# PEER's gathers dealt differently over the mixers: the latent tails' second halves over two expert iterations, the context call over its whole pass

## The chip, the cores and the metric

The kernel runs on one core of one Trainium2 chip. The metric is the device time of one execution in microseconds (us), lower being better. A core has five engines with an instruction stream each: TensorE (PE, matmuls; its weight loads are PEld), VectorE (DVE), ScalarE (ACT), GpSimd (POOL) and SyncE (SP). Each works through its own stream in order; between streams there are only semaphores. Sixteen DMA engines move the data, and here POOL issues all table gathers and SP all weight loads.

## The reference, cut to what matters

Two layers work on 512 latent tokens and 256 context tokens of width 1024, in float32. A layer first mixes tokens and then runs the PEER expert step. The parts that the change touches are the second projection of the query and the experts:

```python
q = (xb @ wq).reshape(-1, PEER_HEADS, 2, half)            # 128 tokens, 8 heads, 2 halves of the key
s = jnp.einsum('nhcd,ckd->nhck', q, keys32)                # 16 rows of 128 scores for each token
sv, si = lax.top_k(s, PEER_TOPK)
cand = sv[:, :, 0, :, None] + sv[:, :, 1, None, :]         # 16 x 16 candidates for each head
cv, ci = lax.top_k(cand.reshape(cand.shape[:2] + (-1,)), PEER_TOPK)
expert = i1 * PEER_KEYS + i2                               # 8 x 16 = 128 experts for each token
u_sel = jnp.take(u, expert, axis=0)
v_sel = jnp.take(v, expert, axis=0)
act = jax.nn.gelu(jnp.einsum('nd,nhkd->nhk', xb, u_sel), approximate=False)
return jnp.einsum('nhk,nhkd->nd', (gate * act), v_sel)
```

Both layers do it for the four latent blocks of 128 tokens, the first layer also for the two context blocks: ten blocks, each with 128 gathers of 128 rows of `u` and as many of `v`.

## The kernel before, in words

There are four mixer passes, in this order: `c0` (context, layer 0), `l0` (latents, layer 0), `c1` and `l1` of layer 1. A pass that has an output ends in two *tails*, one for each half of its tokens (256): `merge` (64 matmul groups of gate and branch, each with its own weights), `outp` (output projection, residual, second norm, transposes) and `query` (16 chunks of the projection to `wq`, then the key scores). So `tail(L0, 1)` is the second half's tail of `l0`.

There are three PEER *calls*: `PC0` with the two context blocks (iterations `it` 0 and 1), `PL0` with the four latent blocks of layer 0 (2 to 5), `PL1` with those of layer 1 (6 to 9). An iteration has 128 slots, a slot being one expert of all 128 tokens. In slot `n` POOL gathers the `u` rows of block `it` (line 3083), DVE multiplies and sums them (a *dot*, line 2251); in the same slots of the next iteration POOL gathers the block's `v` rows and PE adds them up (a *v_sum*, line 1311: four matmuls). So a call runs one iteration with `u` alone, then iterations with `u` and `v`, and one with `v` alone. Gathered rows land in row buffers: 8 where only `u` is gathered, 4 for `u` and 4 for `v` in `PC0`, and 8 and 6 in the latent calls, whose six extra buffers lie where the tail's work lies. POOL therefore waits, before the second iteration of a latent call, for the end of `query1` on PE, DVE and ACT. A gather into a buffer waits for the dot or v_sum that read it last, and POOL's stream alternates `u` and `v`, so one held gather holds all that follow.

A block is *routed* (searched) before its `u` gathers. Its scores come from the query. For the first block of a call they stay in the buffer `SCO`, and DVE searches them within `query0` as they come (`top_keys` and `candidates`, two heads for each group of four score rows). The other three blocks' scores are copied to other places, stored to HBM, read back by ACT into `SCO` (`scores_in`) one iteration ahead, and searched in pieces between the dots of that iteration (`route_part`).

The order on every engine is written by `side_by_side(win, main, side, steps, share)` (line 734). Every unit of the main work (a pass or a tail) has a cost, and after each unit so many side steps follow that the dealt steps keep pace with the cost passed: all `steps` are dealt when `share` of the cost is past. A call has 4 steps (`ROUTE`: the routing of its first block) and 128 for each iteration. Before, the windows are: `l0` with 4 + 3 x 128 steps of `PC0` at share 0.9; `t0` = `tail(L0, 1)` with 4 + 128 steps of `PL0`; `c1` with the next 3 x 128; `o1` (the opening of `l1`) with the last 128; the rest of `l1` alone; `t1` = `tail(L1, 1)` with 4 + 128 steps of `PL1`; then `PL1`'s other four iterations alone.

Of the kernel before, what the change touches and what calls it, by code (L numbers as in the profile page):

```python
# [23 lines left out]
HEADS, TOPK, KEYS = 8, 16, 128  # L24
# [91 lines left out]

def gather_tables():

    buffer, before = {}, {}
    for call in (PC0, PL0, PL1):  # L120
        last, reader = call.first + len(call.blocks) - 1, {}
        for it in range(call.first, last + 2):
            if it == call.first:
                u_ring, v_ring = range(8), ()
            elif it == last + 1:
                u_ring, v_ring = (), range(8 if call is PC0 else 14)
# [4 lines left out]
            for n in range(SLOTS):  # L131
                for kind, ring, i, step in (("u", u_ring, it, "dot"), ("v", v_ring, it - 1, "v_summed")):
                    if call.first <= i <= last:
                        x = ring[n % len(ring)] if len(ring) in (4, 8, 14) else ring[((it - call.first) * SLOTS + n) % 6]
                        buffer[kind, i, n], before[kind, i, n] = x, reader.get(x)
                        reader[x] = (step, i, n)
# [4 lines left out]
ROUTE = 4  # L141
# [159 lines left out]
def query_units(p, f):  # L301

    order = []
# [51 lines left out]
def build(nc, ins, out, known):  # L355
    ctx = ExitStack()
    with ctx:
# [208 lines left out]
        def score_work(x):  # L566

            if x == 0:
                return SCO.rearrange("p (g c t) -> p g c t", g=4, c=2)
            if x == 2:  # L570
                return ODD[:, 0:8, 1, :].rearrange("p (g c) t -> p g c t", g=4)
# [185 lines left out]
        def _(eng):  # L757
# [541 lines left out]
            def peer(call):  # L1299
# [15 lines left out]

                for s in range(ROUTE):
                    yield 0.1
                last = call.first + len(call.blocks) - 1
                for it in range(call.first, last + 2):
                    for n in range(SLOTS):  # L1320
                        if it > call.first:
                            v_sum(it - 1, n)
                        if n == 40 and it == call.first:
                            turned(pr, ("idxT", it), G["i2"], ("experts", it), 0)
                        if n == (HEADS - 1) * TOPK and it + 1 <= last:
                            turned(pr, ("idxT", it + 1), G["i2"], ("experts", it + 1), 0)
                        if n == SLOTS - 1 and it <= last:
                            turned(pr, ("wT", it), G["w"], ("weighed", it, HEADS - 1), P)
                        yield 0.5
# [49 lines left out]
            side_by_side("l0", mixer(L0), side, ROUTE + 3 * SLOTS, 0.9, costs)  # L1379
# [5 lines left out]
            side_by_side("t0", tail(L0, 1), side, ROUTE + SLOTS, 1.0, costs)  # L1385
            fl.marks[("cost", "t0")] = costs
            costs = []
            side_by_side("c1", mixer(C1), side, 3 * SLOTS, 1.0, costs)
# [12 lines left out]
            side_by_side("t1", tail(L1, 1), side, ROUTE + SLOTS, 1.0, costs)  # L1401
# [8 lines left out]
        def _(eng):  # L1410
# [754 lines left out]
            def query(p, f):  # L2165
                mn.stage((f"query{f}", p.name))
                G = peer_work(CALLS[p.name])
                for what, *n in query_units(p, f):
# [5 lines left out]
                    if what == "score" and n[0] == 0:  # L2174
                        eng.wait_ge(*at("scored", p.name, blocks_of(p)[0], n[1]))
# [3 lines left out]
                        fl.mark(("first_routed", p.name), mn.sem)  # L2179
# [3 lines left out]
            def peer(call):  # L2183
# [45 lines left out]
                first, scored_in = call.first, {c.name: pn for pn, c in CALLS.items()}[call.name]  # L2229
                for s in range(ROUTE):  # L2230
                    if s == 0:
                        eng.wait_ge(*at("first_routed", scored_in))
                        centre(pr, G, first)
                        pick_keys(pr, G, 0)
                    if s == 1:
# [1023 lines left out]
```

## Time and profile before

| | us |
|---|---|
| median of 3 runs | 6269.62 (6269.35 to 6273.7) |
| the profiled execution | 6288.95 |
| its span | 6287.1 |

Busy in that span: PE 4122.0 us (66%), DVE 3228.1 us (51%), POOL 2808.9 us (45%), ACT 706.8 us (11%). The DMA engines moved 1739.24 MB. The page cuts the span into 40 equal slices; a digit is the busy share in tenths, and 9 is 90% or more. From the first and last dot and v_sum the stages are read: `PC0` runs from 728 to 1895 us, `t0` with `PL0`'s first dots to 2350, `PL0` ends at 3730, `t1` with `PL1`'s first dots spans 4625 to 4948, and `PL1` alone runs from there to 6267.

### The profile page before, as it was taken

The page shows a single profiled execution, that of the slowest core. Times are in us where ns is not written, and L with a number is a line of the kernel's source. Part 1 is how long each engine was busy: PE and PEld are TensorE (multiplying, and loading weights), DVE is VectorE, ACT ScalarE, POOL GpSimd, SP SyncE. Part 2 cuts the span into 40 slices and gives each one's busy share as a digit, 9 for nine tenths or more (in the row PEclk, how much of TensorE's full clock was granted, in tenths as well). Part 3 has the DMA queues.
Part 4 walks back from the last instruction along what each step waited for, and adds up shares of the span by engine and source line. Part 5 has one row for each costly group of instructions (what it writes and reads, how often), then busy time and mean ns, then how long its engine had stood idle before and what let it go on. Part 6 is the DMA issues. An engine that isn't in the chain of part 4 may idle for free.

```text
span 6287.1 us, 65210 instructions
## 1 busy us (share of the span) xinstructions
PE 4122.0 (66%) x23760; PEld 2531.3 (40%) x23760; DVE 3228.1 (51%) x7726; ACT 706.8 (11%) x1568; POOL 2808.9 (45%) x2606
## 2 busy tenths in 40 slices
PE   5889766777998874544443578888977533333346
PEld 4777544335567662221110234557766400000012
DVE  3522797566525865656544216443278564654420
ACT  1221112114011010000000001233100000000000
POOL 0000144665330446777777640000024677777775
PEclk8999887878999986665555788999989755555557
DMA  6645566987885999999999971112569999999999
GB/s 221 211 154 171 181 231 212 338 321 274 275 294 171 336 338 338 368 340 370 359 378 364 360 281 43 51 47 81 164 237 327 347 357 366 372 358 367 366 366 331
DMA packets 721231, 1739.24 MB, mean 277 GB/s; under 512 B 88912, under 2 KB 371408, under 8 KB 719248
## 3 DMA queue, kind: packets, MB, share of 16 engines
q0 software_dynamic: 380032, 1384.49, 59.6%
q1 hardware_dynamic: 314896, 304.03, 15.5%
q10 hardware_dynamic: 25984, 46.56, 2.1%
q8 instruction: 189, 3.10, 0.2%
q14 instruction: 130, 1.06, 0.0%
HBM read 1706.98 MB, written 27.89 MB: 276 GB/s over the span
## 4 chain that ended last, share of the span: by engine, by line
PE 30%; issue 17%; DMA 13%; POOL 12%; DVE 9%; ACT 2%; another core or an unknown queue 1%; SPq 0%; POOLq 0%; ACTq 0%; DVEq 0%
POOL arena L3083 12%; DMA arena<-in_peer_v,arena 7%; PE bank L1218 7%; PE bank L1311 6%; PE bank L793 4%; DMA arena<-in_peer_u,arena 4%; PE bank L1272 3%; PE bank L1224 3%; DVE arena L2251 2%; PE bank L1173 1%; DMA arena<-in_w_in 1%; PE bank L875 1%; PE bank L804 1%; DMA arena<-x_rows 0%
## 5 line engine op out<-in xcount | busy, mean ns | idle before, releaser
L3083 POOL DMA_INDIRECT arena<-in_peer_u,arena x1280 | 1421.9, 1111 | 2243.1 <-DVE arena L2161 1056.4
L1311 PE MATMUL bank<-arena 128*32 128x256 f32 x10240 | 1209.7, 543 | 1480.1 <-DMA arena<-in_peer_v,arena 1217.4
L2251 DVE CUSTOM_DVE_ANT_0 arena<-arena 128x1024 f32<-128x1024 f32 x1280 | 1541.0, 1223 | 1027.2 <-DMA arena<-in_peer_u,arena 926.1
L3083 POOL DMA_INDIRECT arena<-in_peer_v,arena x1280 | 1360.3, 1063 | 793.9 <-issue 317.5
L1311 PEld LDWEIGHTS bank<-arena 128*32 128x32 f32 x10240 | 313.2, 131 | 2329.4 <-DMA arena<-in_peer_v,arena 1754.7
L1218 PE MATMUL bank<-arena 128*128 128x256 f32 x2560 | 612.4, 394 | 92.3 <-issue 60.2
L793 PE MATMUL bank<-arena 128*128 128x512 f32 (+1 forms) x1600 | 638.8, 553 | 37.9 <-issue 26.1
L1218 PEld LDWEIGHTS bank<-arena 128*128 128x128 f32 x2560 | 500.7, 198 | 186.8 <-issue 104.5
L793 PEld LDWEIGHTS bank<-arena 128*128 128x128 f32 x1600 | 320.9, 207 | 308.1 <-issue 288.4
L1224 PE MATMUL bank<-arena 128*128 128x256 f32 x1280 | 306.6, 382 | 2.3 <-ACT arena L2806 2.3
L1272 PE MATMUL bank<-arena 128*128 128x256 f32 x1280 | 290.9, 390 | 17.5 <-issue 17.5
L1272 PEld LDWEIGHTS bank<-arena 128*128 128x128 f32 x1280 | 250.3, 197 | 55.1 <-issue 19.4
L1224 PEld LDWEIGHTS bank<-arena 128*128 128x128 f32 x1280 | 239.0, 190 | 47.8 <-ACT arena L2806 12.7
L763 PE MATMUL bank<-arena 128*128 128x128 f32 x408 | 94.0, 357 | 234.8 <-DVE arena L1476 133.1
L2019 DVE SCALAR_TENSOR_TENSOR arena<-arena,bank 128x256 f32<-128x256 f32 x120 | 50.4, 420 | 334.7 <-PE bank L1224 294.5
L804 PE MATMUL bank<-arena 128*128 128x256 f32 (+1 forms) x960 | 217.6, 387 | 1.7 <-ACT arena L2592 1.4
L1561 DVE SCALAR_TENSOR_TENSOR arena<-arena 128x512 f32<-128x512 f32 (+1 forms) x360 | 213.8, 658 | 5.8 <-DVE arena L1561 0.4
L2889 ACT ACTIVATE arena<-arena 128x16 f32<-128x16 f32 x80 | 17.2, 215 | 1746.5 <-issue 1012.5
L804 PEld LDWEIGHTS bank<-arena 128*128 128x128 f32 x960 | 182.4, 209 | 39.8 <-issue 16.8
L763 PEld LDWEIGHTS bank<-arena 128*128 128x128 f32 x408 | 64.1, 183 | 275.9 <-issue 186.0
L3045 POOL DMA_DIRECT2D arena<-in_mod_w x20 | 15.0, 756 | 328.3 <-PE bank L831 328.3
L1252 PE MATMUL bank<-arena 128*128 128x256 f32 x640 | 144.3, 388 | 23.5 <-issue 23.5
(271 smaller groups left out, 3903.3 us busy)
## 6 DMA issues: line engine op xcount, KB each, us to landing
arena<-in_w_in SPq DMA_DIRECT2D x152, 1024.0 KB
arena<-in_mod_w POOLq DMA_DIRECT2D x20, 2048.0 KB, 11.5
arena<-in_peer_wq SPq DMA_DIRECT2D x40, 1024.0 KB
arena<-in_w_branch SPq DMA_DIRECT2D x60, 512.0 KB
arena<-in_w_out SPq DMA_DIRECT2D x20, 1024.0 KB
arena<-in_peer_u,arena POOLq DMA_INDIRECT x1280
arena<-in_peer_v,arena POOLq DMA_INDIRECT x1280
arena<-in_w_branch SPq DMA_DIRECT2D x40, 256.0 KB
```

The costliest lines, as they stand in the source:

```text
L763: return nc.tensor.transpose(dst, src, eye)
L793: i = mm(b[:, 0:p.n], w[:, k, m * P:(m + 1) * P], HTk(p)[:, k, :], start=(k == 0), stop=(k == KD - 1))
L804: i = mm(b[:, 0:n], HTk(p)[:, k, t * P:(t + 1) * P], w[:, k, c0:c0 + n], start=(k == 0), stop=(k == KD - 1))
L875: i = mm(b[:, 0:hi - lo], w[:, k, m * P:(m + 1) * P], HTk(p)[:, k, lo:hi], start=(k == 0), stop=(k == KD - 1))
L1218: i = mm(b[:, 0:W], wg[:, k, m * P:(m + 1) * P], HTk(p)[:, k, half], start=(k == 0), stop=(k == KD - 1))
L1224: i = mm(b[:, 0:W], wb[:, k, m * P:(m + 1) * P], YS(p, i_)[:, k, half], start=(k == 0), stop=(k == BB - 1))
L1252: i = mm(b[:, 0:W], ACC[:, k, x % 2 * P:(x % 2 + 1) * P], w[:, k, :], start=(k == 0), stop=(k == KD - 1))
L1272: i = mm(b[:, 0:W], w[:, k, m * P:(m + 1) * P], H2T[:, k, :], start=(k == 0), stop=(k == KD - 1))
L1311: i = mm(banks[6 + g // 2][32 * j:32 * j + 32, (g % 2) * W:(g % 2 + 1) * W], G["ws"][:, g, 32 * m:32 * m + 32], G["row"][ROW_BUFFER["v", i ...
L1561: v.scalar_tensor_tensor(y[:, m, :], cp[:, m, j:j + p.n], tap, y[:, m, :], ALU.mult, ALU.add)\
L2251: v.tensor_tensor_reduce(u, u, G["h2"][it % 2], 1.0, 0.0, ALU.mult, ALU.add, G["dots"][:, n:n + 1]).then_inc(*pr.step("dot", it, n))
L3083: fl.done(eng.indirect_dma_start(G["row"][x], None, table, bass.IndirectOffsetOnAxis(ids[:, n:n + 1], 0)), f"row_landed{x}", (kind + "_lan ...
```

## The change

1. The context call is dealt over all of `l0`: share 1.0 for 0.9.
2. `t0` and `t1` take 4 + 128 + 96 steps (`BESIDE` = 96) for 4 + 128, so 96 slots of the call's second iteration, with a `u` and a `v` gather each, stand beside the tail. `c1` takes 96 fewer; after `t1` 96 fewer stand alone.
3. The third block of a latent call (`halves_of(p)[1][0]`, x = 2) is searched on DVE within `query1`, out of `SCO`, as the first is in `query0`. Its scores are no longer stored and read back. Its routing (`centre`, `pick_keys`, `experts`, `gates`) follows in slots 96, 104, 112 and 120 of the second iteration.
4. The second iteration of a latent call uses 4 and 4 row buffers; 8 and 6 start with the third, and so does POOL's wait for the end of `query1`.

```diff
+ROUTE = 4
+BESIDE = 96
+
+def led(call):
+
+    return (call.first,) if call is PC0 else (call.first, call.first + 2)
+
+def peer_steps(call):
+
+    first, last, steps = call.first, call.first + len(call.blocks) - 1, []
+    for s in range(ROUTE):
+        steps.append(((first, s), None, None))
+    for it in range(first, last + 2):
+        for n in range(SLOTS):
+            s, now = divmod(n - BESIDE, (SLOTS - BESIDE) // ROUTE)
+            lead = (it + 1, s) if it + 1 in led(call) and s >= 0 and now == 0 else None
+            steps.append((lead, (it, n) if it <= last else None, (it - 1, n) if it > first else None))
+    return steps
...
-            elif call is PC0:
+            elif call is PC0 or u[0] < led(call)[-1]:
                 u_ring, v_ring = (0, 1, 2, 3), (4, 5, 6, 7)
             else:
                 u_ring, v_ring = (0, 1, 2, 3, 8, 9, 10, 11), (4, 5, 6, 7, 12, 13)
...
+    order, (lead, *others) = [], halves_of(p)[f]
     for c in range(2 * HEADS):
         order.append(("chunk", c))
-        if f == 0 and c % 4 == 1 and c > 4:
-            order.append(("score", 0, c // 4 - 1))
-    if f == 0:
-        order.append(("score", 0, 3))
-    return order + [("score", x, g) for x in halves_of(p)[f][1 if f == 0 else 0:] for g in range(4)]
+        if c % 4 == 1 and c > 4:
+            order.append(("score", lead, c // 4 - 1))
+    order.append(("score", lead, 3))
+    return order + [("score", x, g) for x in others for g in range(4)]
...
-                    if what == "score" and n[0] == 0:
-                        eng.wait_ge(*at("scored", p.name, blocks_of(p)[0], n[1]))
+                    if what == "score" and n[0] == lead:
+                        eng.wait_ge(*at("scored", p.name, blocks_of(p)[lead], n[1]))
...
-                    if x == 0 and it > 0:
-                        eng.wait_ge(*at("experts", it - 1))
+                    if x % 2 == 0 and it + x > 0:
+                        eng.wait_ge(*at("experts", it + x - 1))
...
-                    if x and g == 3:
+                    if x % 2 and g == 3:
                         eng.wait_ge(*mn.latest())
                         dma(scd[it + x].rearrange("p (g c t) -> p g c t", g=4, c=2), s, f"score_stored{it + x}", ("score_stored", it + x))
...
-            side_by_side("l0", mixer(L0), side, ROUTE + 3 * SLOTS, 0.9)
+            side_by_side("l0", mixer(L0), side, ROUTE + 3 * SLOTS, 1.0)
...
-            side_by_side("t0", tail(L0, 1), side, ROUTE + SLOTS, 1.0)
-            side_by_side("c1", mixer(C1), side, 3 * SLOTS, 1.0)
+            side_by_side("t0", tail(L0, 1), side, ROUTE + SLOTS + BESIDE, 1.0)
+            side_by_side("c1", mixer(C1), side, 3 * SLOTS - BESIDE, 1.0)
...
-            side_by_side("t1", tail(L1, 1), side, ROUTE + SLOTS, 1.0)
+            side_by_side("t1", tail(L1, 1), side, ROUTE + SLOTS + BESIDE, 1.0)
...
-                    if it == call.first + 1 and call is not PC0:
-                        for e in ENG:
-                            eng.wait_ge(*at("end", e, ("query1", "l0" if call is PL0 else "l1")))
+                        if n == 0 and it == led(call)[-1] and call is not PC0:
+                            for e in ENG:
+                                eng.wait_ge(*at("end", e, ("query1", "l0" if call is PL0 else "l1")))
```

Each engine's loop over a call now walks `peer_steps(call)`; what a step does there is the same but for the points above.

PE at the end of `l0`, before. L1252 is the output projection, L763 a transpose, L1272 a chunk of the query, L1285 the scores, L1311 the v_sums:

```order
L1252 MATMUL bank<-arena 128x256 x8
L1311 MATMUL bank<-arena 32x256 x8
L1252 MATMUL bank<-arena 128x256 x40
L763 MATMUL bank<-arena 128x128 x16
L1272 MATMUL bank<-arena 128x256 x48
L1285 MATMUL bank<-arena 128x128 x4
L1272 MATMUL bank<-arena 128x256 x32
```

The same place of the change, in the query (L1290 a chunk, L1303 the scores, L1329 the v_sums):

```order
L1290 MATMUL bank<-arena 128x256 x8
L1329 MATMUL bank<-arena 32x256 x4
L1290 MATMUL bank<-arena 128x256 x8
L1329 MATMUL bank<-arena 32x256 x8
L1290 MATMUL bank<-arena 128x256 x8
L1329 MATMUL bank<-arena 32x256 x4
L1303 MATMUL bank<-arena 128x128 x4
```

Before, the last v_sum of the context call stands within the first output projections; now one or two stand behind each chunk up to the pass's end.

PE in the second query of `l0` (in `t0`), before:

```order
L1252 MATMUL bank<-arena 128x256 x64
L763 MATMUL bank<-arena 128x128 x16
L1272 MATMUL bank<-arena 128x256 x88
L1297 MATMUL bank<-arena 128x128
L1272 MATMUL bank<-arena 128x256 x40
L1285 MATMUL bank<-arena 128x128 x32
```

And of the change:

```order
L1329 MATMUL bank<-arena 32x256 x12
L1303 MATMUL bank<-arena 128x128 x4
L1329 MATMUL bank<-arena 32x256 x4
L1290 MATMUL bank<-arena 128x256 x8
L1329 MATMUL bank<-arena 32x256 x12
L1290 MATMUL bank<-arena 128x256 x8
L1329 MATMUL bank<-arena 32x256 x12
```

Where there was no v_sum, three (12 matmuls) now stand behind each chunk, and the scores come between chunks.

DVE in the same query, before (L2172 is the copy of a chunk, L2251 the dot with its accumulator read):

```order
L2193 TENSOR_TENSOR arena<-arena 128x16
L2251 ISA arena<-arena 128x1024
L2251 ISA arena 128x1
L2251 ISA arena<-arena 128x1024
L2251 ISA arena 128x1
L2172 COPY arena<-bank 128x256
L2251 ISA arena<-arena 128x1024
L2251 ISA arena 128x1
```

And of the change (L2266 is the dot):

```order
L2266 ISA arena<-arena 128x1024
L2266 ISA arena 128x1
L2210 TENSOR_TENSOR arena<-arena 128x16
L2091 MAX arena<-arena 128x8 x2
L2095 MATCH_REPLACE arena<-arena 128x128 x2
L2097 MAX_INDEX arena<-arena 128x8 x2
L2101 MAX arena<-arena 128x8 x2
L2105 MAX_INDEX arena<-arena 128x8 x2
L2114 TENSOR_TENSOR arena<-arena 128x256
L2117 MAX arena<-arena 128x8
L2120 MATCH_REPLACE arena<-arena 128x256
L2121 MAX_INDEX arena<-arena 128x8
```

Four times in the query the whole search of two heads now stands between two dots, with no dot in it.

## Rows read from the trace of the kernel before

**Rows 1.** The page, part 2: the span in 40 slices.

```profile
PEclk8999887878999986665555788999989755555557
DMA  6645566987885999999999971112569999999999
GB/s 221 211 154 171 181 231 212 338 321 274 275 294 171 336 338 338 368 340 370 359 378 364 360 281 43 51 47 81 164 237 327 347 357 366 372 358 367 366 366 331
```

**Rows 2.** The page, part 3: DMA queues (q0 the gathers, q1 SP's weight loads).

```profile
q0 software_dynamic: 380032, 1384.49, 59.6%
q1 hardware_dynamic: 314896, 304.03, 15.5%
```

**Rows 3.** Busy time by stretch, the last four read in other answers of this view.

```profile
core 0: us, PE busy (x) PEld busy (x) DVE busy (x) ACT busy (x) POOL busy (x), PEclk, DMA share, GB/s
728.00:1090.00 362.00, 253.34 (x816) 155.25 (x816) 304.94 (x787) 70.69 (x137) 160.78 (x133) 0.81 0.68 232
1090.00:1160.00 70.00, 41.88 (x279) 25.21 (x279) 46.51 (x135) 18.43 (x40) 40.18 (x40) 0.62 0.81 290
1160.00:1540.00 380.00, 287.77 (x1951) 167.34 (x1952) 222.51 (x482) 87.74 (x199) 226.75 (x215) 0.85 0.91 322
1540.00:1600.00 60.00, 50.57 (x410) 29.95 (x409) 13.87 (x32) 19.90 (x45) 24.33 (x26) 0.91 0.69 227
1600.00:1895.00 295.00, 293.99 (x1779) 188.22 (x1777) 118.66 (x193) 21.71 (x45) 99.38 (x99) 1.00 0.88 291
1895.00:2012.00 117.00, 93.56 (x444) 81.95 (x437) 67.10 (x244) 14.75 (x28) 0.00 (x0) 0.88 0.43 141
...
2029.00:2350.00 321.00, 256.34 (x1138) 220.23 (x1138) 244.93 (x585) 30.63 (x66) 151.18 (x128) 0.92 0.97 341
2350.00:2394.00 44.00, 4.29 (x29) 2.75 (x33) 5.95 (x18) 9.40 (x18) 12.18 (x14) 0.51 0.76 263
...
4625.00:4948.00 323.00, 256.36 (x1139) 219.82 (x1138) 244.60 (x584) 30.45 (x65) 152.09 (x128) 0.92 0.95 331
...
5322.00:5696.00 374.00, 141.10 (x1026) 27.56 (x1026) 217.54 (x501) 5.01 (x12) 276.94 (x257) 0.50 0.98 367
...
2040.00:2060.00 20.00, 13.27 (x46) 10.81 (x46) 18.55 (x51) 0.77 (x2) 11.91 (x10) 0.74 1.04 369
```

**Rows 4.** The same view, of the v_sums (L1311) alone: PE, PEld.

```profile
1600.00:1895.00 295.00, 62.28 (x856) 19.71 (x856) 1.00 0.88 291
```

**Rows 5.** Waits, 1100 to 1540 us.

```profile
PE bank L1311 <- DMA arena<-in_peer_v,arena: 80.0, 38, 6.8
POOL arena L3083 <- DVE arena L2251: 75.8, 19, 11.9
```

**Rows 6.** Groups of instructions, 4625 to 4948 us.

```profile
L2251 DVE CUSTOM_DVE_ANT_0 arena<-arena 128x1024 f32<-128x1024 f32 x128 | 151.6, 1220 | 10.2 <-DMA arena<-in_peer_u,arena 7.3 <-ACTq L2843 2.0 <-DVE arena L2110 0.9
L1218 PE MATMUL bank<-arena 128*128 128x256 f32 x448 | 113.0, 410 | 37.2 <-issue 32.9 <-DVE arena L2019 4.3
```

**Rows 7.** Order of time: one group's search in `query0` of `l1`, first and last rows.

```profile
4560.58 0.49 DVE L2074 MAX8 arena<-arena 128x8 f32<-128x128 f32 x2 [1.15 <-ACT arena L2863]
...
4572.25 0.42 DVE L2110 FIND_INDEX8 arena<-arena 128x8 uint32<-128x256 f32 x1
```

**Rows 8.** Order of time: the first gather after `t1`, and the first dot.

```profile
4950.43 0.94 POOL L3083 DMA_INDIRECT arena<-in_peer_u,arena  x1 [10.70 <-ACTq L2873]
...
4956.94 1.23 DVE L2251 CUSTOM_DVE_ANT_0 arena<-arena 128x1024 f32<-128x1024 f32 x1 [8.28 <-DMA arena<-in_peer_u,arena]
```

**Rows 9.** DMA issues by line: the scores stored.

```profile
score_rows<-arena ACTq DMA_DIRECT2D x7, 1024.0 KB, 4.6
```

**Rows 10.** Order of time: from `t0` to `c1`.

```profile
2356.88 0.94 POOL L3083 DMA_INDIRECT arena<-in_peer_u,arena  x1 [15.19 <-ACTq L2873]
...
2380.99 0.24 DVE L1454 SCALAR_TENSOR_TENSOR arena<-arena 128x8 f32<-128x8 f32 x2 [30.36 <-DMA arena<-mod_rows]
...
2389.95 1.22 DVE L2251 CUSTOM_DVE_ANT_0 arena<-arena 128x1024 f32<-128x1024 f32 x1
```

More of the change, by code:

```diff
@@ L130, in gather_tables @@
                 u_ring, v_ring = (0, 1, 2, 3, 8, 9, 10, 11), (4, 5, 6, 7, 12, 13)
[L131 to L136, printed above, removed]
+            for kind, row, ring, step in (("u", u, u_ring, "dot"), ("v", v, v_ring, "v_summed")):
+                if row:
+                    x = ring[given[kind] % len(ring)]
+                    given[kind] += 1
+                    buffer[(kind,) + row], before[(kind,) + row] = x, reader.get(x)
+                    reader[x] = (step,) + row
     return buffer, before
 ROW_BUFFER, READ_BEFORE = gather_tables()
-ROUTE = 4
 CONST = {}
@@ L1400, in _ @@
             side, costs = peer(PL1), []
-            side_by_side("t1", tail(L1, 1), side, ROUTE + SLOTS, 1.0, costs)
+            side_by_side("t1", tail(L1, 1), side, ROUTE + SLOTS + BESIDE, 1.0, costs)
             fl.marks[("cost", "t1")] = costs
@@ L2227, in scaled_sum @@
                     v.tensor_tensor(XS, XS, YP, ALU.add).then_inc(*pr.step("x_done", it))
[L2229 to L2235, printed above, removed]
-                        pick_keys(pr, G, 1)
-                        experts(pr, G, l, first)
-                    if s == ROUTE - 1:
-                        gates(pr, G, first)
-                    yield 0
@@ new lines, in peer @@
+                last, scored_in = call.first + len(call.blocks) - 1, {c.name: pn for pn, c in CALLS.items()}[call.name]
+                for lead, u_, v_ in peer_steps(call):
+                    if lead:
+                        it, s = lead
+                        if s == 0:
+                            eng.wait_ge(*at("first_routed", scored_in, led(call).index(it)))
+                            centre(pr, G, it)
+                            pick_keys(pr, G, 0)
+                        if s == 1:
+                            pick_keys(pr, G, 1)
+                            experts(pr, G, l, it)
+                        if s == ROUTE - 1:
+                            gates(pr, G, it)
+                    if u_:
+                        it, n = u_
+                        h, k = divmod(n, TOPK)
+                        if n == 0:
+                            eng.wait_ge(*at("h2_in", it))
+                        u = G["row"][ROW_BUFFER["u", it, n]]
+                        eng.wait_ge(*at("u_landed", it, n))
+                        v.tensor_tensor_reduce(u, u, G["h2"][it % 2], 1.0, 0.0, ALU.mult, ALU.add,
+                                               G["dots"][:, n:n + 1]).then_inc(*pr.step("dot", it, n))
+                        if n == 60 and it in led(call):
+                            turned_indices(pr, G, it)
+                        if h and k == 3:
+                            weigh(it, h - 1)
+                        if it + 1 <= last and it + 1 not in led(call):
+                            route_part(it + 1, h, k)
+                        if n == SLOTS - 1:
+                            weigh(it, HEADS - 1)
+                    if v_ and v_[1] == SLOTS - 1:
+                        scaled_sum(v_[0])
+                    yield 0
```

155 lines of the change are left out of this document (66 added, 89 removed).

## The prediction

> **What bounds the kernel now.** I read the page's slices first [rows 1]. From slice 14 to 23 and from 31 on the DMA engines are busy nine tenths and more and move 325 to 380 GB/s, with TensorE's granted clock down to 0.5: those are the latent calls, bound by their gathers. In slices 25 to 29 DMA idles; that is the rest of `l1`, which the change doesn't touch. Next the DMA queues [rows 2]: 2560 gathers take 59.6% of 6287.1 us, 3747 us, so 1.464 us and 0.54 MB each. One iteration of `PL1` alone (256 gathers) takes 374 us, 1.461 us a gather, at a DMA share of 0.98 [rows 3]. The two agree, so a gather in a saturated stretch costs its DMA time, and moving it elsewhere gains only what DMA idles there.
>
> Then the busy time by stretch [rows 3]. The tails are the surprise: `t0` (2029 to 2350) has a DMA share of 0.97 and `t1` (4625 to 4948) 0.95 with 128 gathers only, since the weights of a tail load beside them. DVE waits 7 us for rows there [rows 6]. What else has room is the context pass: DMA at 0.68 in the first iteration, where DVE is busy 305 of 362 us; 0.91 in the second; PE full (294 of 295 us) in most of the third; and 117 us at its end with DMA at 0.43 and no side step.
>
> **The change part by part: the context call.** Steps are dealt by cost, so at each place of `l0` where s steps had been dealt, 0.9 s have been now. The counts before, with v_sums counted by their 8 rows each, are 132 steps at 1090 us, 152 at 1160, 260 at 1540, 282 at 1600 and 388 at 1895; now about 119, 137, 234, 254 and 349, and the last 39 fall into the pass's end. Stretch by stretch [rows 3]:
>
> 728 to 1090: 13 dots fewer with their part of the search. A dot is 1.22 us [rows 6]; two heads' search takes 12.1 us [rows 7], eight heads 48 us over 128 slots, 0.4 us a slot. 13 x 1.6 = 21 us if DVE bounds all of it; it is busy 84%, and I take -15 (0 to -21).
> 1090 to 1160: 15 v and 2 u gathers fewer, 25 us of DMA at a share of 0.81. I take -11 (0 to -25).
> 1160 to 1540: 11 slots fewer. Between 18 us (a dot and search part each) and 32 (two gathers each). PE waits 80 us for `v` rows in about this stretch [rows 5]: -22.
> 1540 to 1600: 20 u gathers more and 2 v fewer, 26 us of DMA into 19 idle. +7 to +26, I take +11.
> 1600 to 1895: 11 v_sums fewer of 62.28/107 = 0.58 us each [rows 4], PE full: -6.
> 1895 to 2012: 39 v_sums more, 23 us of PE, where PE idles 23 us. 0 to +25; PE waits there on chains that a v_sum doesn't always fill, so +15.
>
> Sum -28, with ends -60 and +10.
>
> **The tails.** Each takes 96 slots more, 192 gathers or 281 us of DMA, and as much leaves the stretch behind it, where it costs 192 x 1.461 = 281 us. So what counts is how well the longer tail packs. `t1` needs 0.95 x 323 = 307 us of DMA now, 588 with the gathers; at the share of 0.98 of the iteration alone, 600 us. By bytes, 323 us x 331 GB/s and 192 x 0.54 MB are 211 MB, 574 us at that iteration's 367 GB/s. I take the middle, 587. `t0` by the same two: 604 and 581, 593.
>
> DMA: Bandwidth & Descriptors in the Trainium skill (Specifications) gives an HBM limit of about 358 GB/s for a core. The trace's saturated iteration, at 367 GB/s, is 2.5% above it; by that figure the 211 MB would take 589 us, and there would be nothing to gain by mixing.
>
> To this the search comes. Four times in `query1` DVE is away for 12.1 us [rows 7]. With 4 and 4 buffers at most 8 gathers are out, 11.7 us of DMA, and POOL stands at the next `u`, with the `v` behind it. After the search it takes 6.5 us from a first gather to its dot [rows 8]. If all 8 are out at the start, nothing idles; if 6 are, 8 us do. I take 4, 16 us a tail. So `t1` takes 603 us where tail and moved slots took 323 + 281 = 604: 0; `t0` 609 for 602: +7. DVE's own work in a tail (245 us, 96 dots and 48 us of search more: 410) and PE's (256 and 96 x 0.58: 312) lie under the 600 of DMA. If PE's clock falls to 0.5 as beside the calls now [rows 1], its 312 us become up to 600, and that cover is gone; this stands in the first rival.
>
> The same page (Queues, rings and completion order) says that each DMA engine takes turns between its queues by packets. By it a weight load is not starved by more gathers, but gets its turn; the trace has PE waiting only 33 us at the gates' weights in `t1` [rows 6], with 8 gathers out. By its opposite, strict order, each 1 MB load would wait for 8 gathers.
>
> **Scores.** Two stores and two reads of 1 MB less (of 7 each, [rows 9]) at 304.03 MB in 15.5% of the span, 312 GB/s [rows 2]: 4 x 3.4 us of DMA in saturated stretches, -13.
>
> **The seams.** After `t1` POOL waited 10.70 us for the end of `query1`, and the first dot 8.28 [rows 8]; POOL now meets that wait 32 slots later, when it is long met: -3 of DMA time. After `t0` DVE waits 30.36 us for `c1`'s layer vectors, and dots resume at 2389.95 [rows 10]. Before, 13 gathers went out in that hole, 19 us of DMA; now 8 can be out, 12 us: +7, less what the wait of 15.19 us before them cost: +6. The search no longer stands in the second iteration, where DMA hid it: 0. The routing in slots 96 to 120 has bursts of some 8 us by 4 and 4 buffers, and `c1` has its main work over 288 steps for 384: +6 (0 to 15). The first iterations, `o1`, the rest of `l1` and the last iterations have the same work in the same order: 0.
>
> Tails together 0 + 7 - 13 + 3 + 6 = +3. With the context pass, -25 us. Against the profiled execution's own time, 6288.95 - 25 = 6264; it stood 0.31% above the median of the runs, so that is 6245 there.
>
> **Rivals.** *The thin rings* (slower). The second parts of the tails, 42% of their cost, are what 4 and 4 buffers serve beside main work. They need 281 + 0.42 x 120 = 331 us of DMA, for which the sum above leaves 341. The only stretch of the trace with such rings beside main work, 1160 to 1540, has a share of 0.91 at 322 GB/s [rows 3], with PE waiting for rows and POOL for dots [rows 5]. At 0.90, 331 becomes 368: +27 a tail, +54 in all, +29 net, 6299. It decides once those parts fall under a share of 0.94. For it: the searches, and the clock. Against it: in that stretch the main work has long chains between engines, while a query is plain matmuls.
> *The context pass gives nothing*: the 39 v_sums come on top of the pass's end, and the earlier stretches are held by their own chains. Then +3 net: 6272.
> *Mixed traffic packs better*: single slices of `t0` have shares of 1.04 [rows 3]. If the whole of both tails ran so, 588/1.04 + 16 = 581 and 585 us, 46 us less: -71 net, 6199. Against it, these are slices of 20 us next to others under 0.9.
> That the change doesn't do what it says can be left out: the order shows the v_sums and the search in place.
>
> **How the numbers follow.** Forecast 0.45, thin rings 0.27, nothing from the context pass 0.14, better packing 0.14. The forecast's own range is 6225 to 6265. The range for all is 6197 to 6303: from the packing rival to just above the thin rings, leaving out the worse half of what both could add. A measurement can tell about 0.2%, 12.5 us, from no change. Faster than 6257: 0.36 of the forecast, 0.13 of the packing and 0.02 of the third, 0.51. Within 0.2%: 0.07, 0.10 and 0.05, and 0.01 of the packing, 0.23. Slower: 0.26.
>
> **What would show it.** In the changed profile the context call's last v_sum is at the end of `l0`, that end comes 10 to 45 us earlier, and DMA's share in the pass's last 100 us rises from 0.43 to over 0.7. `t1`, from its first gather to the end of `query1`, takes some 600 us, with a DMA share of 0.96 or more over all and dips at four searches. From there to the end it is 704 gathers, some 1040 us. The forecast is wrong if `t1` takes over 625 us with a share under 0.94 in its second part, if PE is full there at a clock near 0.5, or if `l0` ends no earlier than before.

## The result, and the profile after

The changed kernel takes 6290.96 us (median of 27 runs, 6279.97 to 6309.75), the kernel before in the same comparison 6276.98 us (27 runs, 6259.67 to 6296.38). The ratio is 1.0023, with a 95% interval from 1.0015 to 1.0032: 14 us slower, a little over the 0.2% that counts as a difference here. The forecast was faster, 6245. The profiled execution took 6297.9 us against 6288.95 before, 9 us more, and it is that difference which the stages below add up to. In the changed kernel a dot is L2266, a v_sum L1329, a gather L3101, the search L2091 to L2127.

The page of the changed kernel, its span, slices and two of its queues (columns as in [rows 1, 2]):

```profile
span 6296.0 us, 65211 instructions
PEclk8999887789999887676565789999988775555557
DMA  6645565898887999799999961212579989999999
GB/s 221 215 160 164 189 209 199 310 324 294 288 298 245 330 376 351 266 351 358 364 378 361 367 246 43 57 51 81 164 276 344 365 299 335 366 356 363 362 363 335
...
q0 software_dynamic: 380032, 1384.49, 59.8%
q1 hardware_dynamic: 314896, 304.03, 15.3%
```

Slices 17 and 33, counted from 1, stand out: DMA 7 and 8 among nines, 266 and 299 GB/s where their neighbours move 335 to 365. Slice 33 (5037 to 5194 us) lies in the second part of the longer `t1`. Slice 17 (2518 to 2676) takes in the end of the second part of `t0` and, behind it, a stand of POOL of 30.7 us where DVE waits for `c1`'s layer vectors. Before, each of the two had a 9, with 368 and 357 GB/s [rows 1].

Read stage by stage, from each call's first gather to its last v_sum, in the profiled executions:

| stage | before | after | difference | forecast |
|---|---|---|---|---|
| context pass and call, to `PL0`'s first gather | 2029.1 | 2004.5 | -24.6 | -28 |
| `PL0` | 1700.8 | 1716.3 | +15.5 | +3 for `PL0` and `PL1` together |
| `PL1` | 1642.3 | 1660.2 | +17.9 | (in the +3) |
| the stretch of `l1` between them | 894.7 | 894.5 | -0.2 | 0 |

So the context's part did what was forecast and the tails cost 33 us where 3 were put. Busy time by stretch, changed kernel:

```profile
core 0: us, PE busy (x) PEld busy (x) DVE busy (x) ACT busy (x) POOL busy (x), PEclk, DMA share, GB/s
728.00:1113.00 385.00, 273.47 (x922) 172.33 (x922) 324.21 (x869) 83.40 (x164) 158.47 (x134) 0.80 0.64 218
1113.00:1569.00 456.00, 347.81 (x2396) 198.67 (x2397) 258.98 (x557) 113.56 (x251) 261.63 (x254) 0.87 0.89 313
1569.00:1975.00 406.00, 385.92 (x2321) 261.34 (x2321) 175.98 (x414) 36.15 (x72) 123.86 (x125) 0.97 0.83 279
1890.00:1990.00 100.00, 91.71 (x584) 67.88 (x583) 54.47 (x218) 9.71 (x19) 20.61 (x22) 0.95 0.64 212
2004.00:2260.00 256.00, 174.13 (x650) 141.63 (x650) 226.37 (x545) 14.97 (x40) 168.03 (x130) 0.84 0.98 349
2260.00:2614.00 354.00, 211.97 (x1257) 131.30 (x1257) 175.22 (x438) 15.95 (x34) 203.68 (x190) 0.78 0.92 338
4615.00:4870.00 255.00, 176.53 (x650) 143.08 (x650) 225.91 (x543) 14.85 (x39) 163.82 (x130) 0.83 0.98 350
4870.00:5224.00 354.00, 212.58 (x1257) 131.47 (x1257) 175.43 (x440) 15.95 (x34) 203.97 (x190) 0.76 0.89 326
5324.00:5705.00 381.00, 141.97 (x1035) 27.05 (x1035) 217.95 (x501) 5.00 (x12) 284.44 (x256) 0.50 0.97 360
```

The first three rows are the context call's three iterations. Its last v_sum came at 1895 before and comes at 1975 now, and DMA is at 0.64 in the pass's last hundred microseconds where it was at 0.43 in the last 117 [rows 3]. The two tails read alike: their first part, 128 `u` gathers beside the greater part of the merge, has a DMA share of 0.98; their second, 192 gathers on 4 and 4 buffers beside the end of the merge, the output projection and the query, 0.92 and 0.89, in 354 us. No engine is near full in these second parts. DVE is busy half of the time, PE 60% at a mean granted clock of 0.76 to 0.78.

Who waits for whom in the second part of `t1` (engine, line, waited for: us in all, times, longest), changed kernel:

```profile
PEld bank L1329 <- DMA arena<-in_peer_v,arena: 160.2, 58, 9.7
PE bank L1329 <- DMA arena<-in_peer_v,arena: 130.6, 53, 9.2
POOL arena L3101 <- DVE arena L2266: 79.1, 13, 10.9
DVE arena L2266 <- DMA arena<-in_peer_u,arena: 64.7, 31, 5.9
```

The first and the last are what a stretch bound by gathers shows anyway: consumers wait for rows. The third is the odd one. POOL, which issues the gathers, stood 79 us for dots, in only 13 waits. In order of time, one of them, changed kernel (start and duration in us, engine, line, operation, and in brackets the engine's idle time ahead of it):

```profile
5070.25 0.49 DVE L2091 MAX8 arena<-arena 128x8 f32<-128x128 f32 x2 [1.46 <-ACT arena L2878]
...
5073.71 0.94 POOL L3101 DMA_INDIRECT arena<-in_peer_v,arena  x1 [0.30 <-issue]
...
5082.05 0.42 DVE L2127 FIND_INDEX8 arena<-arena 128x8 uint32<-128x256 f32 x1
5082.66 1.22 DVE L2266 CUSTOM_DVE_ANT_0 arena<-arena 128x1024 f32<-128x1024 f32 x1 [0.19 <-DVE arena L2127]
...
5084.70 1.14 POOL L3101 DMA_INDIRECT arena<-in_peer_u,arena  x1 [10.05 <-DVE arena L2266]
```

DVE begins the search of two heads at 5070.25 and is back at 5082.47. POOL has gone on until each free buffer is out (5073.71) and then stands 10.05 us at a `u` gather whose buffer holds a row that no dot has read; the `v` gathers behind it stand too, though PE has free rows for them. What DMA did meanwhile, slices of 20 us of the same kernel:

```profile
5055.00:5075.00 20.00, 13.63 (x88) 9.11 (x88) 9.67 (x34) 0.60 (x1) 13.61 (x13) 0.91 1.00 363
5075.00:5095.00 20.00, 9.58 (x48) 5.46 (x48) 12.75 (x40) 0.38 (x1) 8.33 (x7) 0.72 0.63 219
5095.00:5115.00 20.00, 13.51 (x88) 8.10 (x88) 7.88 (x14) 0.49 (x2) 14.89 (x13) 0.77 1.01 388
5115.00:5135.00 20.00, 14.24 (x75) 9.43 (x76) 14.69 (x58) 0.98 (x2) 7.32 (x7) 0.74 0.62 224
```

A slice with a search idles DMA for 37% of 20 us, 7.4 us; the slices between are full, so nothing is made up. There are four such stands in each tail: of 10.0, 10.9, 10.5 and 8.9 us in `t1`, and of 10.0, 11.2, 12.6 and 9.3 us in `t0`.

The same search in shorter windows, and the ones in which DMA stands behind the other three of `t1`:

```profile
5070.25:5079.50 9.25, 5.57 (x40) 3.43 (x40) 7.91 (x42) 0.38 (x1) 3.49 (x4) 1.00 1.04 398
5079.50:5086.50 7.00, 5.51 (x19) 3.80 (x20) 6.38 (x16) 0.00 (x0) 1.50 (x2) 0.55 0.03 13
5129.00:5136.50 7.50, 6.88 (x24) 4.70 (x24) 6.71 (x20) 0.00 (x0) 1.17 (x2) 0.61 0.01 2
5179.00:5186.00 7.00, 2.82 (x24) 1.66 (x22) 6.34 (x18) 0.38 (x1) 1.33 (x2) 0.98 0.01 4
5212.50:5218.50 6.00, 3.09 (x16) 1.98 (x16) 5.60 (x14) 0.60 (x1) 1.54 (x2) 0.50 0.02 6
```

What was out when DVE left kept DMA full for 9.25 us. Then nothing moved for 7 us, of which 4 came after the search's end: a dot of 1.2 us has to free a buffer, POOL issues into it at 5084.70, and the first bytes move at about 5086.5. In `t0` the same stands are 6.5 us (from 2469), 6 (2519), 10 (2565.5) and 6.5 (2601.5), each at a share of 0.01 to 0.06. The eight add up to 56.5 us. (These windows count a transfer where it starts, so a short one can pass a share of 1.)

### The profile page after: what moved, and what is told of

Its sections match the earlier page's. It is cut to its first block and busy times, and to the rows that moved or that the text cites. A ratio compares the mean times of both kernels' runs of the same rounds, so it can differ in the third digit from the quotient of the medians.

```text
span 6296.0 us, 65211 instructions
## 1 busy us (share of the span) xinstructions
PE 4160.2 (66%) x23760; PEld 2565.7 (41%) x23760; DVE 3226.6 (51%) x7726; ACT 711.2 (11%) x1574; POOL 2812.7 (45%) x2606
## 5 line engine op out<-in xcount | busy, mean ns | idle before, releaser
L3101 POOL DMA_INDIRECT arena<-in_peer_u,arena x1280 | 1427.0, 1115 | 2202.2 <-DVE arena L2176 953.6
L1329 PE MATMUL bank<-arena 128*32 128x256 f32 x10240 | 1141.6, 514 | 1383.0 <-DMA arena<-in_peer_v,arena 1210.8
L2266 DVE CUSTOM_DVE_ANT_0 arena<-arena 128x1024 f32<-128x1024 f32 x1280 | 1538.7, 1223 | 970.4 <-DMA arena<-in_peer_u,arena 880.6
L3101 POOL DMA_INDIRECT arena<-in_peer_v,arena x1280 | 1359.1, 1062 | 843.0 <-PE bank L1329 353.3
L1329 PEld LDWEIGHTS bank<-arena 128*32 128x32 f32 x10240 | 293.6, 126 | 2158.8 <-DMA arena<-in_peer_v,arena 1693.0
L1236 PE MATMUL bank<-arena 128*128 128x256 f32 x2560 | 656.1, 415 | 174.6 <-DVE arena L2036 55.9
L1236 PEld LDWEIGHTS bank<-arena 128*128 128x128 f32 x2560 | 528.6, 210 | 289.1 <-issue 129.4
L811 PEld LDWEIGHTS bank<-arena 128*128 128x128 f32 x1600 | 314.8, 203 | 297.7 <-issue 280.0
L1290 PE MATMUL bank<-arena 128*128 128x256 f32 x1280 | 334.4, 424 | 14.6 <-issue 14.6
L1242 PE MATMUL bank<-arena 128*128 128x256 f32 x1280 | 314.3, 389 | 7.0 <-ACT arena L2821 7.0
L1290 PEld LDWEIGHTS bank<-arena 128*128 128x128 f32 x1280 | 270.2, 215 | 84.8 <-issue 42.2
L1242 PEld LDWEIGHTS bank<-arena 128*128 128x128 f32 x1280 | 242.9, 193 | 57.3 <-ACT arena L2821 19.0
L822 PEld LDWEIGHTS bank<-arena 128*128 128x128 f32 x960 | 181.2, 207 | 39.2 <-issue 16.2
L781 PEld LDWEIGHTS bank<-arena 128*128 128x128 f32 x408 | 63.5, 182 | 264.0 <-issue 165.5
L1270 PE MATMUL bank<-arena 128*128 128x256 f32 x640 | 163.9, 418 | 10.3 <-DVE arena L2064 6.0
```

What stands on the lines that cost most here:

```text
L781: return nc.tensor.transpose(dst, src, eye)
L811: i = mm(b[:, 0:p.n], w[:, k, m * P:(m + 1) * P], HTk(p)[:, k, :], start=(k == 0), stop=(k == KD - 1))
L822: i = mm(b[:, 0:n], HTk(p)[:, k, t * P:(t + 1) * P], w[:, k, c0:c0 + n], start=(k == 0), stop=(k == KD - 1))
L1236: i = mm(b[:, 0:W], wg[:, k, m * P:(m + 1) * P], HTk(p)[:, k, half], start=(k == 0), stop=(k == KD - 1))
L1242: i = mm(b[:, 0:W], wb[:, k, m * P:(m + 1) * P], YS(p, i_)[:, k, half], start=(k == 0), stop=(k == BB - 1))
L1270: i = mm(b[:, 0:W], ACC[:, k, x % 2 * P:(x % 2 + 1) * P], w[:, k, :], start=(k == 0), stop=(k == KD - 1))
```

## The experiments

The searches of the third block, at four places of `query1`, were the suspect; the rival was the prediction's own, that 4 and 4 buffers beside main work lose by themselves. First the two parts of the change apart. Ratios, and microseconds given beside them alone, are those on record for the comparison; the quotient of two medians can differ from them by up to 0.0015. Ratios are to the kernel before on the same chip; medians differ from chip to chip (the kernel before: 6272.88, 6310.86 and 6278.68 on the three chips used), so ratios compare across groups and medians only within one.

**The context's part alone** (the kernel before, its three calls of `side_by_side` for `l0`):

```diff
-            side_by_side("l0", mixer(L0), side, ROUTE + 3 * SLOTS, 0.9, costs)
+            side_by_side("l0", mixer(L0), side, ROUTE + 3 * SLOTS, 1.0, costs)
```

> The kernel before with one edit: the context call dealt over all of l0 (share 1.0 for 0.9). Both theories on the tails say the same here: the two profiles put PL0's first gather at 2029.1 us before and 2004.5 us in the change, so this edit alone is worth about -25 us, a ratio of 0.996. A rival, that those 25 us came only because PL0's first steps were dealt otherwise, or are given back by PL0, expects 0.999 to 1.001.

Measured: 6255.16 against 6272.88 us, 0.9968 (0.9954 to 0.9981), -20 us by the ratio and -18 between the medians. `PL0`'s first gather is at 2004.5, the same as in the change. This part is faster, and `PL0` gives some of it back (1707.4 us for 1700.8 in the profiles).

**The tails' part alone** (the change, with that share set back to 0.9).

> The change without its context edit (share 0.9 again), so the tails' part alone. If the parts add up: PL0 took 15.5 us and PL1 17.9 us more in the changed profile, so +33 us, a ratio of 1.005. If the context edit and the tails interact, it differs from that by over 10 us.

Measured: 6313.77 against 6272.88, 1.0058 (1.0036 to 1.0081), +36 us by the ratio and +41 between the medians. -20 and +36 make +16, beside the +14 of both together. No interaction shows within the intervals; the whole loss is in the tails.

**The search cut in four** (the change; each group's search becomes four pieces, the key search and the candidates of one head at a time, dealt as steps of the query of their own, so that one to two slots' work stands between them):

```diff
+def pieces(f, g):
+    return [("search", g, x) for x in range(4 if f else 0)]
...
+            order += pieces(f, c // 4 - 1)
...
+                    if what == "search":
+                        yield 2.4
+                        continue
...
-                        for h in (2 * n[1], 2 * n[1] + 1):
+                        for h in (2 * n[1], 2 * n[1] + 1) if f == 0 else ():
...
+                    if what == "search":
+                        (top_keys if n[1] % 2 == 0 else candidates)(
+                            *((mn, G, SCO) if n[1] % 2 == 0 else (mn, G)), 2 * n[0] + n[1] // 2)
...
```

> The change, with the third block's search cut in four pieces for each group of scores (two heads' key search and candidates apart, some 3 us each), with a cost of 2.4 each in the deal, so that about two slots' gathers, dots and v_sums stand between pieces. Theory of the search: POOL stands 10 us behind each 12 us search because four u buffers are all that DVE can leave unread; four searches a tail leave some 35 us of DMA idle in each. Then this kernel gets back 15 to 30 us a tail: 30 to 60 us faster than the change, ratio to before 0.993 to 0.998. Theory of the thin rings: eight buffers beside main work lose in any order; then it is within 10 us of the change, 1.001 to 1.003.

Measured: 6239.41 against 6272.88, 0.9932 (0.991 to 0.9955). The same instructions on the same buffers, only not in one piece, and the change turns from slower to faster. `PL0` takes 1688.8 us and `PL1` 1629.1, 27.5 and 31.1 less than in the change; the same two kernels profiled later on one chip are 34.9 and 27.3 apart. The 58.6 us of both calls stand beside the 56.5 us for which DMA stood behind the eight searches. Busy time by stretch, split search: `t1`'s two parts, and the 32 slots after them that stand alone:

```profile
4585.00:4858.00 273.00, 192.22 (x755) 157.87 (x756) 228.95 (x555) 15.86 (x42) 166.39 (x129) 0.86 0.98 348
4858.00:5172.00 314.00, 186.02 (x1170) 105.19 (x1168) 171.37 (x431) 18.45 (x35) 206.67 (x193) 0.73 0.97 356
5172.00:5267.00 95.00, 33.01 (x248) 6.21 (x248) 55.38 (x96) 3.31 (x5) 71.27 (x62) 0.52 0.96 351
```

DMA's share in the second part is 0.97 for the change's 0.89, and POOL's waits for dots fall; from the same kernel's waits there:

```profile
PE bank L1339 <- DMA arena<-in_peer_v,arena: 112.1, 57, 5.2
POOL arena L3118 <- DVE arena L2280: 46.6, 9, 16.8
```

The longest, 16.8 us, stands at the start of the iteration and not at a search; no stand of such length comes later, and DMA stands 1.5 us at most beside a piece. The window above begins behind that first stand; the iteration from its start is compared below, and has 0.95. PE waits for `v` rows much as before the split (112.1 us for 130.6), so those waits were never the cause.

**No search in the second query** (the change, third block's search left out there; the third block then gathers by the second's keys, so this kernel leaves work out).

> The change with the third block's search in the second query left out (48 us of DVE work a tail; the third block of each latent call then gathers by the second block's keys, so part of the computation is missing). Theory of the search: all of its loss goes, 25 to 35 us a tail, 50 to 70 us faster than the change, ratio to before 0.991 to 0.995; DMA's share in t1's second part rises from 0.89 to 0.96 or more. Theory of the thin rings: the share stays under 0.93 and the time within 20 us of the change, ratio 0.999 or more.

Measured: 6227.27 against 6272.88, 0.992 (0.9898 to 0.9942). The second part of `t1`:

```profile
4832.00:5162.00 330.00, 209.69 (x1268) 130.51 (x1268) 136.37 (x242) 16.78 (x35) 205.25 (x193) 0.79 0.97 356
```

With some 35 us of DVE work less than with the split search, DMA's share is the same 0.97. This kernel deals the steps as the change does, so the other deal of the split kernel isn't what gave the time back. So it was not the search's work that cost, but that it stood in one piece; and 4 and 4 buffers beside a query carry 0.97. From this kernel the split one is 0.0012 away, within the intervals.

**How long may a piece be?** Two pieces of some 6 us (a whole head each, cost 4.8) for four of 3:

> The split search in two pieces for each group of scores (one head each, some 6 us, cost 4.8 in the deal) for four of 3 us. If what counts is whether a piece is longer than the gathers in flight last (4 u and 4 v, 11.7 us of DMA at most, of which a piece of 6 us uses about half), it is as fast as the four pieces: within 8 us of them, ratio to before 0.992 to 0.995. If the loss is proportional to the length of a piece, it gives back a third of the 50 us: ratio 0.995 to 0.998.

Measured: 6272.53 against 6310.86, 0.994 (0.9925 to 0.9954). Pieces of 12 us lose all of the gain (1.0023 and, again below, 1.0032), and by the ratios pieces of 6 can't be told from pieces of 3 (0.9932), which ran on another chip. The profiles tell them apart. The second iteration of `t1` from its first `u` gather to that of slot 96, in the change, with pieces of 6 us, with pieces of 3, and without the search:

```profile
4863.00:5226.00 363.00, 217.73 (x1279) 135.44 (x1278) 180.30 (x447) 16.34 (x35) 207.95 (x193) 0.76 0.90 327
4862.00:5200.00 338.00, 196.67 (x1185) 115.03 (x1185) 176.77 (x439) 17.87 (x34) 204.58 (x193) 0.73 0.93 338
4840.00:5168.00 328.00, 193.19 (x1185) 112.27 (x1185) 175.56 (x440) 17.26 (x33) 206.02 (x193) 0.73 0.95 349
4828.00:5161.00 333.00, 212.42 (x1278) 132.57 (x1276) 139.36 (x248) 16.85 (x36) 205.89 (x193) 0.79 0.97 356
```

From the tail's first gather to the last dot before slot 96, `t0` and `t1` take 615 and 615 us in the change, 596 and 597 with pieces of 6, 588 and 588 with pieces of 3 (586 and 588 on another chip), and 588 and 585 without the search. So pieces of 3 us cost nothing that shows, pieces of 6 some 9 us a tail, about 1 us each, and pieces of 12 some 27 us, about 7 each. The loss isn't in proportion to the length: an estimate that fits both is that a piece costs what it is longer than some 5 us. The search shown above gives the same: DMA went on for 9.25 us after DVE left and needed 4 us after it was back. The 9 us rest on two tails of one profile; the same kernel with 112 slots differs by up to 2 us in this stretch between two chips, and the change by up to 7. The 8 gathers that can be out are 11.7 us of DMA, so a piece of half of that already costs something. That the bound is what the gathers in flight cover fits all of these, but no run moved their number beside a piece of 12 us, so that much is argued.

**The whole search early, but the old deal** (the context's part, the whole search in `query1` in one piece, 128 slots beside each tail as before):

> The context edit and the third block's whole search (12 us pieces) in the second query, but the tails with 4 + 128 steps, the extra row buffers from the second iteration and POOL's wait there, as before. Theory of the cover: eight buffers of u alone and fewer gathers for each unit of the tail, so a search costs little; what is gained is the four 1 MB transfers of scores, 13 us. Ratio 0.994 to 0.997, at or under the context edit alone (0.9968). Rival: the 12 us away from the rows cost the same wherever they stand (8 times 6 to 8 us), ratio 1.000 to 1.005.

Measured: 6348.78 against 6310.86, 1.006 (1.0044 to 1.0075). The expectation, faster, was wrong. Two of the gathers in its `t1`, each the first after a search, and slices of 20 us at its end:

```profile
4953.67 1.14 POOL L3101 DMA_INDIRECT arena<-in_peer_u,arena  x1 [12.19 <-DVE arena L2266]
4976.63 1.15 POOL L3101 DMA_INDIRECT arena<-in_peer_u,arena  x1 [11.70 <-DVE arena L2266]
...
4940.00:4960.00 20.00, 17.66 (x86) 15.47 (x85) 18.29 (x63) 2.05 (x3) 6.43 (x6) 1.00 0.73 250
4960.00:4980.00 20.00, 12.12 (x54) 10.51 (x53) 17.37 (x65) 1.96 (x5) 6.64 (x7) 0.82 0.48 174
4980.00:5000.00 20.00, 8.30 (x34) 6.88 (x32) 18.04 (x66) 0.38 (x1) 5.32 (x6) 0.76 0.50 171
5000.00:5020.00 20.00, 5.48 (x34) 5.29 (x34) 17.79 (x64) 2.98 (x5) 0.00 (x0) 0.67 0.18 73
```

DVE is busy 18 of 20 us, PE falls off, DMA falls to 0.5 and then 0.18: DVE had 245 us of work in 323 [rows 3], and 48 us of search more make it the bound of the short tail's end. The tail takes 362 us for 326. POOL stands some 12 us behind a search, as in the change or longer, though all eight buffers are for `u`: the expectation that they would cover it failed, and its rival, that a search costs the same wherever it stands, forecast 1.000 to 1.005 and came nearer. POOL then waits 23.6 us more for the query's end. How much is DVE's load and how much the single pieces, this run doesn't tell, since the split search wasn't tried in the short tail. With its search in one piece, the early search needs the longer deal.

**How far may the slots go?** The split search with the query dealt over 64 and over 112 slots of the second iteration, and, on a third chip, over 96 again beside 112:

> The split search in four pieces with 64 slots of the second iteration beside the tails for 96 (the third block's routing then in slots 64, 80, 96 and 112). If the tails are bound by the sum of DMA time, the place of 32 slots makes no difference: within 8 us of the kernel with 96, ratio 0.992 to 0.995. If more gathers beside a tail fill DMA's idle time there, it is 10 to 20 us slower than with 96, ratio 0.995 or more.

Measured: 6270.04 against 6310.86, 0.9938 (0.9922 to 0.9954).

> The same with 112 slots beside the tails (routing in slots 112, 116, 120 and 124, so closer to the third iteration's first gathers). Bound by the sum of DMA time: within 8 us of the kernel with 96, ratio 0.992 to 0.995. A rival: the routing now comes too late for POOL, which wants the third block's indices when slot 124's row is read; then each latent call has a hole of 10 us or more, ratio 0.996 or more.

Measured: 6244.96 against 6310.86, 0.9906 (0.9889 to 0.9922).

> The split search in four pieces with 96 slots beside the tails, again beside the change on one chip: 40 to 60 us faster than the change, ratio to before 0.991 to 0.995.

Measured: 6237.02 against 6278.68, 0.9931 (0.9912 to 0.9949).

> The split search with 112 slots, on the chip of the other two. Its ratio stood 0.0026 under that of 96 slots, but on another chip, and its profile has the same length of the latent calls to 5 us. If the place of the last slots makes no difference, within 0.002 of the kernel with 96; if more gathers beside the tail pack better, 0.002 to 0.004 under it.

Measured: 6228.89, 0.9921 (0.9906 to 0.9935). On one chip 112 slots are 25 us under 64, and the slowest of their five runs is faster than the fastest of the other's six (6257.82 against 6263.16); the profiles put 17 of it in `PL0` and 13 in `PL1`. On the other, 112 slots are 8 us under 96, which the runs don't separate. So the expectation of 8 us at most holds between 96 and 112 and not for 64: more slots beside the tail than 64 do help. Why 64 are slower wasn't looked into, and where between 64 and 96 the gain ends is open. Pieces of 6 us over 96 slots, on the chip of the first pair, took 6272.53, 28 us over pieces of 3 over 112; that is more than the 8 us of the slots, and agrees with the profiles above. The split search over 112 slots beats both kernels: 50 us under the one before, 65 under the change.

**Thin rings with nothing else** (the context's part alone, and 4 and 4 buffers through the second iteration of each latent call):

```diff
-            elif call is PC0:
+            elif call is PC0 or it == call.first + 1:
```

> The kernel with the context edit alone, and the second iteration of each latent call on 4 and 4 row buffers for 8 and 6 (no tail's deal changed, no search moved). The profiles without the 12 us searches have a DMA share of 0.97 beside the tail on 4 and 4 buffers, so by the theory of the search thin rings alone cost little: 0 to 10 us for each latent call (the change took 99 us for the last 32 slots of such an iteration, the kernel with 8 and 6 buffers 92.5), ratio to before 0.997 to 0.999 against 0.9968 for the context edit alone. Theory of the thin rings: 20 us or more a call, ratio over 1.002.

Measured: 6275.27 against 6278.68, 0.9994 (0.9984 to 1.0004), where the same kernel with its own buffers had 0.9968 (0.9954 to 0.9981) on another chip: 0.0026, 16 us; the two intervals don't meet, by 0.0003, but stand on two chips. It is over the forecast of 0.997 to 0.999 and under the over 1.002 that the theory of the thin rings wanted. The profiled executions show less: `PL0` 1702.9 and `PL1` 1648.3 us against 1707.4 and 1640.8, +3 together, and the same call varies by 7 us between two profiles without any edit (`PL0`: 1700.8 before, 1707.4 with the context's part). Between 3 and 16 us for two whole iterations, then, and which is left open: thin rings alone cost little, or a part of what the rival had (54 us). They don't stand beside a tail here, as the rival had them.

**The change again**, on that chip:

> The change itself, beside the two split kernels on one chip. Ratio to before 1.001 to 1.004, as measured.

Measured: 6294.09 against 6278.68, 1.0032 (1.0019 to 1.0045). The verdict repeats.

## Why the prediction was wrong

*What bounds the kernel*: right. Gathers in a saturated stretch kept their price within 2%: 256 in 374 us before and 381 now (the last row of the stretches above), and 704 in 1045 us after `t1`, where the forecast had some 1040.

*The context call*, forecast -28: measured -24.6 in the profile and -20 by the runs of it alone. The signs of what would show it came, but for one size: DMA in the pass's last 100 us rose to 0.64 only, not over 0.7. The term was right, and the rival that this part gives nothing fell. Its ends were added wrongly: the six terms' ends make -77 and +27, not -60 and +10.

*The tails without their searches*, forecast -29 (3 less the 32 of the searches): with the search split, -12 and -13 us, -25.2 in all. The estimate of how a longer tail packs, 587 us of transfers for `t1` and 593 for `t0`, came out at 587.8 and 588 from the first gather to slot 96 of the second iteration, with the search split. That it is so near is in part luck, since it was the middle of 574 and 600. The terms for scores and seams can't be told apart at this size; their sum held. The 33 us before the gates' matmuls, which the prediction read as a wait for weights, stand in the row as "issue" [rows 6], so that row says nothing of how loads and gathers share the queues; no term used it.

*The searches*: this is the step that failed. The prediction named the place, the mechanism and the number of occurrences, and then sized each at 4 us, the middle of 0 us, if all 8 gathers are out at the start, and 8 us, if 6 are. Two gathers are 2.9 us, so these two ends can't come from one working. The end of 0 left out the restart: behind the search DMA stood 4 us more until a dot, an issue and the first bytes had passed, so that even 8 gathers freshly out leave some 12.1 + 4 - 11.7 = 4.4 us (an estimate from that search). The 4 us taken as the middle were the best case. Measured, the stands of POOL are 9 to 12.6 us, DMA stands 6 to 10 us behind each of the eight searches, and cutting the search gave back 27.5 us in `PL0` and 31.1 in `PL1`, 7 and 8 us for each of the four. The 16 us a tail should have been 27.5 and 31.1, 26.6 us too little for both. With them the forecast of -25 becomes +2; the other 7 us are the context's part and the rest of the tails, each 3 to 4 us less than forecast. `t1` to slot 96 took 614.8 us for a forecast of 603, `t0` 615.1 for 609. The optimistic end was never near: in the search shown, what was out, a share of a weight load among it, lasted 9.25 us for the search's 12.1. The reason is probably that DMA is the bound there, so its consumers wait for rows, which come a few at a time: when DVE turns to the search, the gathers out are in all stages of being served. That the pessimistic end is therefore the natural one in a stretch bound by DMA is argued from this, not tested elsewhere.

*The thin rings* was the rival nearest to the truth: slower, 6299 for 6291, and its sign (a share under 0.94 in the second part) is met in both tails, 0.92 and 0.89. But the mechanism was not the one it gave, so that its number came near is luck. The same rings carry 0.95 to 0.98 beside the same query once the search is cut or gone; 0.91 in the context's second iteration had been taken from a pass whose main work has chains of its own. The right answer was a mixture that the prediction had split between its forecast and its rival: the forecast's mechanism at the rival's price.

*The Trainium skill's* HBM limit of about 358 GB/s for a core (DMA: Bandwidth & Descriptors, Specifications) was weighed as a reason for no gain. The split kernel's second part ran at 349 to 356 GB/s in `t1`, by the window, and the gathers alone at 360 to 367 over 370 us and more, so the limit is somewhat passed by gathers alone and not by the mixture; it did not decide the sign. *Better packing* (a share of 1.04 throughout) fell: no stretch of 250 us shown was over 0.98.

The whole, from the profile: -24.6 for the context, +33.4 for the tails, of which 58.6 are the searches in one piece and -25.2 everything else. That is +8.8 of +9.

## What to carry to other kernels

A DMA-bound total gains only where DMA idled, and it loses wherever an uninterrupted piece on a consumer engine outlasts the transfers in flight less the time of the restart. Here, with at most 8 gathers of 1.46 us out (11.7 us), pieces of 12 us lost about 7 us each, pieces of 6 about 1 us, and pieces of 3 nothing that could be measured. When work moves beside a transfer-bound stretch, list its longest piece and compare it with half of the ring's depth in microseconds rather than with all of it (here some 5 us went free), and where it comes near, size the loss or cut the piece. If the gathers for two consumers are issued by one engine in order, the consumer that stalls holds the other's transfers too, as POOL's stand at a `u` gather held the `v` gathers here.

## What was not expected of the hardware

DMA was full until its queue ran dry and then stopped at once: a share of 1.04 in the 9.25 us after a search began, 0.03 in the 7 us behind. A slice of 20 us between two searches ran at 388 GB/s, more than the 360 to 367 of a long saturated stretch. That is no making up of the loss: such slices stand in undisturbed stretches too (401 GB/s from 5100 to 5120 us of `PL1` in the run with the early search, at a share of 1.02), and single slices scatter around the long mean. The kernel before differed between chips by more than the whole effect (medians of 6272.88, 6278.68 and 6310.86 us), while the ratios of the change in its two comparisons agreed (1.0023 and 1.0032).
